# Retention stage of a hybrid block on eight cores: queries computed two chunks ahead, their transposes and the forward state's copy at other places in the order

**Profiler page.** The page is one execution under the profiler, slowest core; times in us unless marked ns, Lnnn a source line. Parts: engine busy times, 40 slices in busy tenths (PEclk is TensorE's granted clock), DMA queues, the critical chain, the costliest instruction groups (busy, mean ns, idle before and its releaser), DMA issues.

```text
span 892.0 us, 15005 instructions; the slowest of 8 cores (889.3 to 892.0 us)
## 1 busy us (share of the span) xinstructions
PE 813.2 (91%) x4785; PEld 405.2 (45%) x4872; DVE 456.6 (51%) x1090; ACT 390.1 (44%) x682; POOL 336.0 (38%) x372
## 2 busy tenths in 40 slices
PE   0079999999987999999999999999999999999996
PEld 0045445555544454545444444444444444444443
DVE  2458525787677867658524423443265511343336
ACT  3589646888567555546442221222122211122122
POOL 0136423655567754545410213212242233232333
PEclk9999999999999999999999999999999999999998
DMA  7988942230191000001210573345007070035143
GB/s 245 286 271 196 212 96 84 78 107 11 22 160 35 4 7 5 7 4 25 46 26 1 104 133 48 58 84 96 1 1 142 13 178 0 9 110 166 36 154 141
DMA packets 23426, 75.81 MB, mean 85 GB/s; under 512 B 2859, under 2 KB 9131, under 8 KB 21686
## 3 DMA queue, kind: packets, MB, share of 16 engines
q0 software_dynamic: 5328, 27.27, 18.6%
q1 hardware_dynamic: 18022, 47.59, 16.4%
HBM read 93.72 MB, written 8.39 MB: 114 GB/s over the span
## 4 chain that ended last, share of the span: by engine, by line
PE 81%; ACT 6%; DVE 4%; DMA 4%; issue 3%; SPq 1%; POOL 1%; DVEq 0%; ACTq 0%; POOLq 0%
PE P L350 66%; PE P L727 6%; DMA wt<-ada_w 4%; ACT tm L928 3%; PE P L383 2%; PE P L432 2%; PE P L405 1%; DVE vb L1241 1%; ACT st L920 1%; PE P L493 1%; PE P L595 1%; PE P L604 1%; DVE cm L1249 1%; PE P L517 1%; PE P L596 0%
## 5 line engine op out<-in xcount | busy, mean ns | idle before, releaser
L350 PE MATMUL P<-xmt,vb 128*128 128x512 bf16 x1251 | 281.1, 379 | 4.7 <-DVE wt L1327 2.0
L350 PEld LDWEIGHTS P<-xmt,vb 128*128 128x128 bf16 x1280 | 124.5, 98 | 152.6 <-issue 3.9
L350 PE MATMUL P<-wt,xmt 128*128 128x512 bf16 x667 | 156.0, 382 | 5.4 <-ACT xmt L784 3.8
L350 PE MATMUL P<-xmt,wt 128*128 128x512 bf16 x488 | 115.9, 379 | 2.4 <-ACT tm L928 0.9
L1513 POOL TENSOR_TENSOR kz<-tm,wt 128x1024 bf16<-128x1024 f32 x16 | 45.7, 2857 | 161.6 <-DVE wt L1327 161.6
L350 PEld LDWEIGHTS P<-wt,xmt 128*128 128x128 bf16 x688 | 65.3, 98 | 78.7 <-issue 6.8
L350 PEld LDWEIGHTS P<-xmt,wt 128*128 128x128 bf16 x512 | 48.8, 98 | 55.1 <-issue 1.8
L1346 DVE SCALAR_TENSOR_TENSOR tm<-tm,P 128x512 f32<-128x512 f32 x32 | 22.0, 688 | 88.1 <-PE P L350 88.1
L1529 POOL TENSOR_TENSOR st<-st,tm 128x512 bf16<-128x512 bf16 x32 | 39.8, 1244 | 66.3 <-DVE tm L1346 66.3
L1290 DVE TENSOR_TENSOR wt<-P,wt 128x512 f32<-128x512 f32 x32 | 22.2, 693 | 81.3 <-ACT wt L956 81.3
L350 PE MATMUL P<-vb,wt 128*128 128x512 bf16 x256 | 61.7, 387 | 1.3 <-DVE wt L1290 1.3
(11 more groups left out here) (178 smaller groups left out, 1168.6 us busy)
## 6 DMA issues: line engine op xcount, KB each, us to landing
kz<-x SPq DMA_DIRECT2D x24, 512.0 KB, 7.6
wt<-x SPq DMA_DIRECT2D x24, 512.0 KB, 4.7
vb<-w_conv POOLq DMA_DIRECT2D x16, 512.0 KB, 10.2
out<-wt SPq DMA_DIRECT2D x15, 512.0 KB, 3.6
st<-ada_w SPq DMA_DIRECT2D x2, 2048.0 KB, 14.3
wt<-ada_w SPq DMA_DIRECT2D x2, 2048.0 KB, 29.2
vb<-w_mix POOLq DMA_DIRECT2D x8, 512.0 KB, 11.4
cm<-rope SPq DMA_DIRECT2D x33, 64.0 KB, 3.7
```

What stands on the lines that cost most here:

```text
L350: ins = e.matmul(pf(b)[:, 0:wid], lhsT=lhs_(k), rhs=rhs_(k), start=(k == 0), stop=(k == 7))
```

**Starting point.**

| | before |
|---|---|
| time, median of three | 893.96 us |
| profiled execution: time, span | 893.61 us, 892.0 us |
| busy share PE, DVE, ACT, POOL | 91%, 51%, 44%, 38% |
| chain that ended last: PE, ACT, DVE | 81%, 6%, 4% |
| of it PE L350 (the eight-matmul helper) | 66% |
| mean granted TensorE clock, slowest core | 0.995 |

**Computes.**

```python
xm = rmsnorm(x, norm_w) * (1 + sc_x) + sh_x
h, bg, cg, za, q, k, v, zb, ga, gb = split(xm @ w_in)      # q, k: 8 heads of 64; v: 8 heads of 128
q, k = rope2d(q), rope2d(k)
# retention, per head and direction, chunks of 128 tokens (shown: forward)
scores = (q_n @ k_n.T) * dmask                  # inside a chunk
cross  = (q_n * q_dec) @ state                  # state before the chunk
o_n    = scores @ v_n + cross
state  = chunk_decay * state + (k_n * k_dec).T @ v_n
# both directions are added, then
ret_n = (o - mean(o)) * rsqrt(var(o) + EPS) * gn_w          # per head
y_b = (silu(zb) * ret_n) @ w_b
y_a = (silu(za) * bg * dwconv(cg * h)) @ w_a
out = rmsnorm(x + g_x * ((sigmoid(ga) * y_a + sigmoid(gb) * y_b) @ w_out))
```

**Modification.** TensorE's order in a chunk becomes scores, transposes of the next chunk's queries, projection of the queries two chunks ahead, filler, outputs. In chunk 0 both fillers stand ahead of the outputs and the query work behind. ScalarE empties those transposes right after `normed`, and copies the forward state of the next chunk near the end of a chunk instead of at the start. The last chunk's normalisation and transposes move ahead of the late fillers. VectorE's and GpSimd's query work follows the new order. No arithmetic is added or left out.

```diff
@@ fillers (TensorE, ScalarE and VectorE share these lists)
-            qbank[n + 1 if n else 1] = 5 if n else 7
-            b = PAIRS[(2 * n + 2) % 3] + (5,)
-            fill[n] = [[], [e[0]], [e[1]], [], [e[2]]]
+            qbank[n + 2] = 5
+            b = PAIRS[(2 * n + 2) % 3]
+            fill[n] = [[e[0]], [e[1]], [], [], []] if n else [[e[0], e[1]], [], [], [], [e[2]]]
...
-            fill[n] = [[g[0]], [g[1]], [], [g[2], g[3]], [g[4], g[5]]]
+            fill[n] = [[g[0]], [g[1]], [], [g[2], g[3]], [g[4], g[5]]] if n < NCH - 2 else [[g[0], g[1]], [g[2]], [], [g[3]], [g[4], g[5]]]
@@ TensorE
+            def next_queries(n):
+                if n + 1 < NCH:
+                    query_t(n + 1)
+                if n + 2 < NCH:
+                    query(n + 2)
             for n in range(NCH):
                 scores(n)
-                if 0 < n < NCH - 1:
-                    query(n + 1)
+                if n:
+                    next_queries(n)
                 fill(FILL[n][0])
                 outputs(n)
+                if n == 0:
+                    next_queries(n)
                 fill(FILL[n][1])
                 if n:
                     ret_t(n - 1)
                 fill(FILL[n][2])
                 fill(FILL[n][3])
-                if n + 1 < NCH:
-                    query_t(n + 1)
                 fill(FILL[n][4])
...
             hcg(0, 0)
+            ret_t(15)
             fill(LATE[0:1])
             hcg(0, 1)
             fill(LATE[1:2])
-            ret_t(15)
@@ ScalarE
+            fstate(0)
             for n in range(NCH):
-                fstate(n)
                 if n:
                     normed(n - 1)
+                    if n + 1 < NCH:
+                        query_t(n + 1)
                 fill(FILL[n][0])
+                if n == 0:
+                    query_t(1)
                 fill(FILL[n][1])
                 if n:
                     ret_t(n - 1)
                 fill(FILL[n][2])
                 fill(FILL[n][3])
                 if n + 1 < NCH:
-                    query_t(n + 1)
+                    fstate(n + 1)
+                else:
+                    normed(15)
                 fill(FILL[n][4])
             hcopy(0, 0)
-            normed(15)
+            ret_t(15)
             fill(LATE[0:1])
             hcopy(0, 1)
             fill(LATE[1:2])
-            ret_t(15)
@@ VectorE (GpSimd likewise)
-                if 0 < n < NCH - 1:
-                    query(n + 1)
+                if 0 < n < NCH - 2:
+                    query(n + 2)
                 fill(FILL[n][0])
                 factors(n)
+                if n == 0:
+                    query(2)
```

More of the change, by code:

```diff
@@ L88, in fillers @@
         if n < 4:
-            qbank[n + 1 if n else 1] = 5 if n else 7
-            b = PAIRS[(2 * n + 2) % 3] + (5,)
-            e = [g + (b[i],) if g else None for i, g in enumerate(early[n])]
-            fill[n] = [[], [e[0]], [e[1]], [], [e[2]]]
-        else:
-            if n < NCH - 1:
-                qbank[n + 1] = bank()
+            qbank[n + 2] = 5
+            b = PAIRS[(2 * n + 2) % 3]
+            e = [g + (b[i % 2],) if g else None for i, g in enumerate(early[n])]
+            fill[n] = [[e[0]], [e[1]], [], [], []] if n else [[e[0], e[1]], [], [], [], [e[2]]]
+        else:
+            if n < NCH - 2:
+                qbank[n + 2] = bank()
             g = [x + (bank(),) if x else None for x in plan[n]]
-            fill[n] = [[g[0]], [g[1]], [], [g[2], g[3]], [g[4], g[5]]]
+            fill[n] = [[g[0]], [g[1]], [], [g[2], g[3]], [g[4], g[5]]] if n < NCH - 2 else [[g[0], g[1]], [g[2]], [], [g[3]], [g[4], g[5]]]
         fill[n] = [[g for g in place if g] for place in fill[n]]
     late = [x for n in range(16, 20) for x in plan[n] if x]
-    late = [x + ((5, 5)[i] if i < 2 else (0, 5, 3, 4)[i % 4],) for i, x in enumerate(late)]
+    late = [x + ((5, 5)[i] if i < 2 else (3, 0, 5, 4)[i % 4],) for i, x in enumerate(late)]
     return fill, qbank, late
@@ L1483, in pool @@
                     e.wait_ge(S["Fst"], n + 1)
-                    if n:
+                    if n > 1:
                         e.wait_ge(S["nmr"], 2 * n)
                     else:
-                        e.wait_ge(S["qfb"], 2)
+                        e.wait_ge(S["qfb"], 2 + n)
                     e.tensor_tensor(out=RF[0:64], in0=RF[0:64], in1=dch[0:64, 0:8].unsqueeze(2).broadcast_to([64, 8, 128]), op=ALU.mult).then_inc(S["Fmul"], 1)
                     e.wait_ge(S["Fmul"], n + 1)
-                if 0 < n < NCH - 1:
-                    query(n + 1)
+                if 0 < n < NCH - 2:
+                    query(n + 2)
                 for q in range(2):
```

**Forecast.** TensorE was taken to bound the chunk loop nearly everywhere, so only its idle time could return: 2.7, 1.6 and 4.2 make 8.5 us, with about 1 us at the loop's end 9.5, near 884.5 us, range 880 to 890.

**Effect.** Change in run time: -0.43%.

The changed kernel takes 890.81 us against 893.94 us (medians of the same rounds). The ratio is 0.9957 with a 95% interval of 0.9945 to 0.9969; it counts only the fast runs, while the medians count all, and in a slow run a group of cores shows a lower clock and a longer time. So it is faster by about 3.1 us, a third of what was forecast, and outside the forecast range of 880 to 890 us.

The account below looks back on a forecast made before the run.

Parts of the forecast that it names:

- two fillers now lie between: At the first outputs, TensorE's 1.6 us wait for the masked scores was to be covered by fillers; all 1.6 us counted.
- an early chunk at 8.4 us: Early chunks of 9.30 us: VectorE's work with latencies holds them at some 8.4, so 2.7 of 4.8 us waits return.
- the second half of the outputs: Its twelve waits for the normalisation, 4.6 us, shrink as ScalarE starts it without the state's copy ahead; 4.2 us counted.
- keep TensorE busy meanwhile: During the normalisation before the outputs' second half, one more transposition and a projection occupy TensorE; part of the 4.2 us.
- the end of the loop: TensorE idles 3.35 of 54.00 us there; the earlier last normalisation and transposes should return about 1 us.
- The way named for the other side: Late state copy delays gates, stopping TensorE about 1 us in each of 14 chunks; near 898 us; slower by over 1%: 0.06.

**Why the prediction was wrong in size, point by point.**

The forecast was 884.5 us, from 893.96; measured were 890.81 us, 3.1 us faster instead of 9.5. The direction was right, and the size failed above all in one stretch, the first five chunks of the loop: 4.3 us were to come back there, and 4.7 us were lost (one query projection more, which now falls into them, is taken off). Behind them 7.9 us came where 5.2 were counted, which made the miss smaller than it would have been.

**The main cause.** Chunk 2's queries are now made in chunk 0, behind its outputs and statistics, and chunk 1 needs their transposes at once. TensorE stood 4.03 us at the end of chunk 0, and its clock fell behind that. With chunk 0 alone put in another order (chunk 2's queries projected right behind the scores, one filler back behind the outputs, and the last filler's bank emptied before the state's copy), the kernel took 886.52 us, 4.3 us less, 4.24 of them in the first five chunks. What the change gained came from its other part: with queries, transposes and fillers put back and only the state's copy and the last normalisation moved, the kernel took 886.33 us, with chunks 5 to 13 as in the full change (128.88 and 129.05 us). So the new query order lost in the first five chunks more than half of the 7.9 us that the change gained behind them.

**The failed step: "two fillers now lie between".** The forecast counted the 1.6 us wait for chunk 0's masked scores as won because fillers cover it. That wait did go. What the new order of chunk 0 costs was not counted: the queries of chunk 2 come behind fillers and outputs on TensorE and behind the statistics on VectorE. TensorE stood 4.03 us, in place of 1.65. Behind it the granted clock was 0.57 over 3.5 us: from the scores of chunk 1 to its first filler it took 3.93 us (260.49 to 264.42 us), where the same matmuls take 2.51 us in chunk 10 (376.39 to 378.90 us). So the stop cost 2.4 us more than the wait that went, and the clock another 1.4. A dependency shortened in one chunk had to be paid in an earlier one, where the pipeline of queries starts.

**The failed step: an early chunk at 8.4 us.** This was the busy time of VectorE with some latency, and 2.7 us were to come of it in three chunks. Chunks 1 to 4 took 9.27, 10.19, 9.32 and 15.31 us, where before they took 9.66, 9.29, 9.10 and 13.68. Nor did it come where the stop was gone: with chunk 0 in the other order, chunks 2 to 4 were 2.35 us longer than before. The waits changed their place: none is left for transposed queries, but the fillers wait 3.5 us for banks that the normalisation frees, and the transposes 2.5 us for the bank that they share with the transposes of the normalised outputs (`ret_t`). What runs around there is a chain over three engines. One of its turns in the changed kernel, from one state addition (L1288) to the next, over the state's copy (L926), the normalisation (L934), the filler in the bank that it frees (L350), and the statistics behind the outputs (L1260):

```profile
280.49 1.22 DVE L1288 TENSOR_TENSOR tm<-tm,st 64x1024 f32<-64x1024 f32 x1
...
281.80 1.06 ACT L926 ACTIVATE st<-tm 64x1024 bf16<-64x1024 f32 x1 [1.08 <-DVE tm L1288]
...
282.76 2.86 ACT L934 ACTIVATE tm<-P,cm 128x128 bf16<-128x128 f32 x8
...
284.38 1.89 PE L350 MATMUL P<-xmt,wt 128*128 128x512 bf16 x8 [1.08 <-ACT tm L934]
...
286.82 0.89 DVE L1260 BATCH_NORM_STATS2 cm<-P 128x6 f32<-128x128 f32 x4 [1.04 <-PE P L596]
...
290.27 1.22 DVE L1288 TENSOR_TENSOR tm<-tm,st 64x1024 f32<-64x1024 f32 x1
```

It takes 9.78 us a turn. No engine is full in it, so the busy time of the fullest was no measure of it. With chunk 0 in the other order and the clock at its upper level throughout, the fillers of the next chunks start 9.78 us apart as well. That this chain holds the early chunks is read from the traces; no run shortened it cleanly. Moving the fillers of chunks 1 to 3 behind the outputs again gave no time in the whole (891.07 us): chunk 3 fell to 7.85 us, but in chunk 4 a filler waited 2.53 us, and on the slowest core the clock fell a second time (0.64 over 4.8 us) and the chunk took 16.92 us.

**Right: the second half of the outputs.** The forecast was that ScalarE, freed of the state's copy at a chunk's start, normalises earlier and 4.2 of 4.6 us of waits go, in twelve pieces. ScalarE and the scores in the timeline of the kernel before, chunk 10:

```profile
371.18 0.40 PE L581 MATMUL P<-tm,kz 64*128 64x128 bf16 x8
...
371.89 1.04 ACT L920 ACTIVATE st<-tm 64x1024 bf16<-64x1024 f32 x1
372.84 2.86 ACT L928 ACTIVATE tm<-P,cm 128x128 bf16<-128x128 f32 x8
```

and the same chunk in the changed kernel:

```profile
376.39 0.40 PE L581 MATMUL P<-tm,kz 64*128 64x128 bf16 x8
...
377.10 2.90 ACT L934 ACTIVATE tm<-P,cm 128x128 bf16<-128x128 f32 x8
```

The normalisation starts 0.71 us behind the scores instead of 1.66, and a chunk takes 14.31 us instead of 14.74. Chunks 5 to 13 gained 3.78 us, and with the last two of these waits, 1.8 us behind chunk 14, it came to 5.6 us, more than the 4.2 counted: a wait listed with 0.27 us made a chunk 0.43 us longer. With the copy and the last normalisation moved and the query order as before, these chunks take the same 128.9 us, so the transposes and the projection that "keep TensorE busy meanwhile" were not needed for it.

**Mis-sized: the end of the loop.** About 1 us was counted, and from chunk 14 on 4.08 us came, of which 1.8 us are the last two of the waits for the normalisation, counted above. So some 2.3 us stand against the 1 us. A late filler's wait of 1.3 us and one of 0.9 us at the convolution matmuls behind the late fillers, both for VectorE, went whole; one of 0.9 us for ScalarE's emptying of a filler's bank is new.

**The way named for the other side.** Gates (ScalarE's instructions that empty a filler's bank) behind the late state copy were to stop TensorE about 1 us in each of 14 chunks. It showed in chunk 0 alone, where ScalarE had a gate behind a copy that waited 4.57 us. Putting that gate first gave 0.6 us (890.23), since the late queries held TensorE nearly as long. In chunks 5 to 13 TensorE was busy 128.90 of 129.00 us. The Trainium skill, "TensorE: Matmul & The Clock Gate", in the specification table at its head, says that ScalarE's queue is strictly first in, first out; this trace agrees: the gate's filler was done at 256.5 us, and the gate started at 259.67, behind the copy.

**What to carry to other kernels.**

Before a load or projection is put further ahead in a software pipeline, the first turns are to be walked through on their own: what must now be ready one turn sooner, and which engine makes it behind what. A short turn in which no engine is full is set by a chain through several engines; taking one wait out of it moves the wait, unless the chain itself gets shorter, and the moved wait can cost more than the old one, where TensorE's clock falls behind it. When one stop has two causes that end at nearly the same time, taking away one can show next to nothing (0.6 us here, for the gate alone), and only both together show what they cost (4.3 us).

**What the runs showed of the hardware.**

TensorE's clock fell in a stage that had full clock before. In the changed kernel TensorE had stood 4.03 us before it fell (0.57 granted over the next 3.5 us, the lower level of 1.2 GHz for most of it, then 1.00 again). With the gate alone put first (the emptying of the last filler's bank before the state's copy) it had stood 0.94 and 2.86 us, with eight short matmuls between, and a projection then took 2.90 us instead of 1.89 (granted clock 0.62 over 3.4 us). With both causes gone and no stop over 1.3 us, the first five chunks had 1.00 on every core. With the fillers of chunks 1 to 3 back behind the outputs, every core waited 2.4 to 2.5 us at one filler of chunk 4; the clock fell behind it on three cores (0.64 over 4.8 us on the slowest) and stayed at 1.00 on five. The Trainium skill, "TensorE: Matmul & The Clock Gate", in its section "HAM oscillation — how this bites in real kernels", says that waits for DMA between bursts of matmuls put the array back to half its clock. The traces agree with that for a wait on other engines, a stop of 4.03 us, then 0.57 granted; the wait of 2.5 us did it on some cores only.
